# Input norm of a hybrid decoder layer: x loaded with features on partitions instead of transposed on TensorE

## What was changed

The host also passes x (own tiles, then those of the previous half) transposed, as `x_feat`, features on partitions: `x_feat[i][p, k*128 + t]` is feature k*128+p of token t of tile i. It takes the place of `xprev`; `x` stays for the residual. The steps become:

- NA: ScalarE squares a tile (fp32). For tiles 0 to 2 VectorE, for later tiles GpSimd, writes x times g in bf16 into one of three buffers `xg`.
- NR: VectorE sums the squares over the 16 feature blocks. NS: TensorE sums over the partitions with an fp32 product by ones, giving the sum of every token in every partition (and, for own tiles, one token on each partition). NB: ScalarE turns these into 1/rms.
- NH: VectorE multiplies `xg` by 1/rms into hT or hTp.
- V for block 0 takes `xg`, and ScalarE scales by 1/rms as it copies the bank out. The first two value products run in quarters of 4 matmuls, as their weights land, with filler matmuls between (VS).
- The first x loads wait for single weight loads instead of three; the loads of the first weights after the value weights follow tile 5's scaling on GpSimd.

```diff
+    for s in (("NA", 0), ("NR", 0), ("NS", 0), ("NB", 0), ("NH", 0), ("NA", 1), ("NR", 1), ("VS",), ("NB", 1), ("NH", 1), ("NA", 2), ("NR", 2)):
+        put(*s)
+    put("V", 0, 0)
+    put("V", 0, 1)
+    put_stat(2)
+    put("NA", 3)
+    for j in range(2, 9):
+        put_norm(j)               # NR j+1, NH j, NA j+2
         put("V", 0, j)
+        put_stat(j + 1)           # NS j+1, NB j+1
...
     # GpSimd (VectorE for i < 3)
+    def scaled(e, i, done):
+        g16 = cols[:, C_GPRE:C_GPRE + KC].unsqueeze(2).to_broadcast([P, KC, P])
+        e.wait_ge(x_in[i % 3], 16 * (i // 3 + 1))
...
+        if xg_prev[i] is not None:
+            e.wait_ge(ne_dve, xg_prev[i] + 1)
+            if xg_prev[i] < 9:
+                e.wait_ge(d_pe, d_no[("V", 0, xg_prev[i])] + 1)
+        e.tensor_tensor(out=xg[xg_of[i]], in0=xt[i % 3].rearrange("p (k t) -> p k t", k=KC), in1=g16, op=ALU.mult).then_inc(done, 1)
...
     # TensorE
+        def warm(n):
+            for _ in range(n):
+                e.matmul(out=pss[:, 0:P], lhsT=zero_bf, rhs=ones_bf, start=True, stop=True)
+        def stat(i):
+            e.wait_ge(nr_dve, i + 1)
...
+            ins = e.matmul(out=nst[i % 2][:, 0:P], lhsT=ones_ff, rhs=part[i % 2], start=True, stop=True)
+            if i < 9:
+                ins = e.matmul(out=nst[i % 2][:, P:P + 1], lhsT=part[i % 2], rhs=ones_f, start=True, stop=True)
+            ins.then_inc(ns_pe, 1)
-            if kind == "NT":
-                i = s[1]
-                e.wait_ge(nx_dve, i + 1)
-                if i >= 2:
-                    e.wait_ge(ne_dve, i - 1)
-                for k in range(KC):
-                    ins = e.transpose(out=tp[i % 2][:, k, :], in_=xn[i % 3][:, k * P:(k + 1) * P], identity=ident_bf)
-                ins.then_inc(nt_pe, 1)
+            if kind == "VS":
+                quarter(0, 0)
+                warm(16)
+                quarter(0, 1)
+                quarter(1, 0)
+                quarter(1, 1)
+                stat(1)
+                warm(8)
+                quarter(0, 2)
+                quarter(1, 2)
+                warm(16)
+                quarter(0, 3)
+                quarter(1, 3)
...
     # ScalarE
-                e.activation(out=xn[i % 3], in_=xt[i % 3], func=AF.Square, accum_out=g3[:, 0:1]).then_inc(n_act, 1)
+                if i >= 1:
+                    e.wait_ge(nr_dve, i)
+                e.activation(out=xsq.rearrange("p k t -> p (k t)"), in_=xt[i % 3], func=AF.Square).then_inc(sq_act, 1)
...
+                    e.activation(out=vN[0][:, s[2], :], in_=dps[bank_of[d_no[s]]], func=AF.Copy, scale=gstat[:, 2 * s[2] + 1:2 * s[2] + 2]).then_inc(v_act, 1)
...
     # VectorE
-                e.tensor_scalar(out=xn[i % 3], in0=xt[i % 3], scalar1=gstat[:, 3 * i + 2:3 * i + 3], scalar2=None, op0=ALU.mult).then_inc(nx_dve, 1)
+                e.tensor_reduce(out=part[i % 2], in_=xsq.rearrange("p k t -> p t k"), axis=mybir.AxisListType.X, op=ALU.add).then_inc(nr_dve, 1)
...
-                e.tensor_tensor(out=dst, in0=tp[i % 2], in1=g16.to_broadcast([P, KC, P]), op=ALU.mult).then_inc(ne_dve, 1)
+                e.tensor_tensor(out=dst, in0=xg[xg_of[i]], in1=rrow[i % 2].unsqueeze(1).to_broadcast([P, KC, P]), op=ALU.mult).then_inc(ne_dve, 1)
...
     # SyncE's queue
-            if i == 2:
-                for u in range(3):
-                    e.wait_ge(w_sem[u], 16)
+            if i in (2, 3):
+                e.wait_ge(w_sem[2 * i - 4], 16)
             if i >= 3:
-                e.wait_ge(nx_dve, i - 2)
+                e.wait_ge(sq_act, i - 2)
+                e.wait_ge(*xg_made(i - 3))
```

More of the change, by code:

```diff
@@ L44, in build_program @@
     x_d = din("x", (T, D))
-    xp_d = din("xprev", (TP, D))
+    xf_d = din("x_feat", (17, P, D))
     mem_d = din("mem", (256, D))
@@ L93, in build_program @@
     zero_bf = g0.at("zeros", (P, P), BF16)
+    ones_ff = g0.at("ones_ff", (P, P), F32)
     ones_f = g0.at("ones_f", (P, 1), F32)
@@ L157, in put_pf, with put_norm, put_stat @@
         put("PF", h, i)
[L159 to L164, removed]
+    def put_norm(i):
+        if i < 16:
+            put("NR", i + 1)
+        put("NH", i)
+        if i < 15:
+            put("NA", i + 2)
+    def put_stat(i):
+        if i < 17:
+            put("NS", i)
+            put("NB", i)
+    for s in (("NA", 0), ("NR", 0), ("NS", 0), ("NB", 0), ("NH", 0), ("NA", 1), ("NR", 1), ("VS",), ("NB", 1), ("NH", 1), ("NA", 2), ("NR", 2)):
[6 more added lines that the diff above has]
+        put_norm(j)
         put("V", 0, j)
[L166 to L169, removed]
+        put_stat(j + 1)
+    put("I")
+    put_norm(9)
+    put_stat(10)
     nt = 10
@@ L176, in build_program @@
             if b < 2 and nt < 17:
-                put("NT", nt)
-                put("NA", nt + 2)
+                put_norm(nt)
+                put_stat(nt + 1)
                 nt += 1
@@ L453, in build_program @@
     khp = [Region(181 + 2 * i, 183 + 2 * i).at("khp%d" % i, (P, 8, P), BF16) for i in range(4)]
-    xn = [Region(lo, lo + 4).at("xs%d" % i, (P, D), BF16) for i, lo in enumerate((181, 185, 202.5))]
+    xg = [Region(lo, lo + 4).at("xg%d" % i, (P, KC, P), BF16) for i, lo in enumerate((22, 202.5, 54))]
+    xsq = Region(181, 189).at("xsq", (P, KC, P), F32)
+    xg_of = [i % 3 if i < 9 else i % 2 for i in range(17)]
+    xg_prev = [max([j for j in range(i) if xg_of[j] == xg_of[i]], default=None) for i in range(17)]
+    part = [Region(11 + i, 12 + i).at("part%d" % i, (P, P), F32) for i in range(2)]
+    rrow = [Region(206.5, 207.75).at("rrow0", (P, P), F32), Region(207, 207.75).at("rrow1", (P, P), F32)]
     S0b = [Region(185 + i, 186 + i).at("S0b%d" % i, (P, 4, P), BF16) for i in range(2)]
@@ L525, in build_program @@
     with contextlib.ExitStack() as st:
-        tp = [st.enter_context(nc.psum_tensor("tp%d" % i, [P, KC, P], BF16))[:] for i in range(2)]
+        nst = [st.enter_context(nc.psum_tensor("nst%d" % i, [P, 512], F32))[:] for i in range(2)]
+        for i in range(2):
+            st.enter_context(nc.psum_tensor("over%d" % (20 + i), [P, 512], F32))
         dps = [st.enter_context(nc.psum_tensor("dps%d" % i, [P, 512], F32))[:] for i in range(2)]
@@ L556, in build_program @@
     x_in = [S("x_in%d" % i) for i in range(3)]
-    n_act, nx_dve, ne_dve, nt_pe = S("n_act"), S("nx_dve"), S("ne_dve"), S("nt_pe")
+    sq_act, xg_dve, xg_pool, nr_dve, ns_pe, nb_act, ne_dve = S("sq_act"), S("xg_dve"), S("xg_pool"), S("nr_dve"), S("ns_pe"), S("nb_act"), S("ne_dve")
     d_pe, v_act, pv_act, f_act, q_dve, pf_act, g_act, g_dve, go_dve = S("d_pe"), S("v_act"), S("pv_act"), S("f_act"), S("q_dve"), S("pf_act"), S("g_act"), S("g_dve"), S("go_dve")
@@ L579, in build_program @@
     gfin_in = S("gfin_in")
-    ident_in, cols_in, c_in, i_dve, i_act, i_pool = S("ident_in"), S("cols_in"), S("c_in"), S("i_dve"), S("i_act"), S("i_pool")
+    cols_in, c_in, i_dve, i_act, i_pool = S("cols_in"), S("c_in"), S("i_dve"), S("i_act"), S("i_pool")
     MM = [0]
@@ L624, in bank_free @@
         return g_dve, 3 * s[1] + s[2] + 1
+    xg_made = lambda i: (xg_dve, i + 1) if i < 3 else (xg_pool, i - 2)
+    nb_no = lambda i: 4 * min(i, 9) + 2 * max(i - 9, 0)
     tile_no = lambda hb, n: 9 * hb + (0 if n == 8 else n + 1)
@@ L655, in await_w @@
         return w_loads[i][0]
+    def scaled(e, i, done):
+        g16 = cols[:, C_GPRE:C_GPRE + KC].unsqueeze(2).to_broadcast([P, KC, P])
+        e.wait_ge(x_in[i % 3], 16 * (i // 3 + 1))
+        e.wait_ge(cols_in, 16)
+        if xg_prev[i] is not None:
[3 more added lines that the diff above has]
+        e.tensor_tensor(out=xg[xg_of[i]], in0=xt[i % 3].rearrange("p (k t) -> p k t", k=KC), in1=g16, op=ALU.mult).then_inc(done, 1)
     def pe_program(e):
@@ L684, in pe_program, with quarter @@
         hv = lambda hh: slice(hh * P, (hh + 1) * P)
+        def warm(n):
[3 more added lines that the diff above has]
+            e.wait_ge(nr_dve, i + 1)
+            if i >= 2:
+                e.wait_ge(nb_act, nb_no(i - 1))
+            ins = e.matmul(out=nst[i % 2][:, 0:P], lhsT=ones_ff, rhs=part[i % 2], start=True, stop=True)
+            if i < 9:
+                ins = e.matmul(out=nst[i % 2][:, P:P + 1], lhsT=part[i % 2], rhs=ones_f, start=True, stop=True)
+            ins.then_inc(ns_pe, 1)
+        def quarter(j, q):
+            key = uses[j][q]
+            w = await_w(e, f_loads[key])
+            w_done[f_loads[key]] = (d_pe, last_use[key] + 1)
+            e.wait_ge(*xg_made(j))
+            for k in range(4 * q, 4 * q + 4):
+                ins = e.matmul(out=dps[bank_of[j]], lhsT=xg[j][:, k, :], rhs=w[:, k % 4, :], start=(k == 0), stop=(k == KC - 1))
+            if q == 3:
+                ins.then_inc(d_pe, 1)
         def front(s):
             kind = s[0]
-            if kind == "NT":
-                i = s[1]
-                e.wait_ge(nx_dve, i + 1)
-                if i >= 2:
-                    e.wait_ge(ne_dve, i - 1)
-                for k in range(KC):
```

(109 more changed lines are left out.)

## The program it belongs to

```python
def rmsnorm(x, g):
    xf = x.astype(jnp.float32)
    y = xf * lax.rsqrt(jnp.mean(xf * xf, axis=-1, keepdims=True) + EPS)
    return (y * g.astype(jnp.float32)).astype(x.dtype)

h = rmsnorm(x, g_pre)                 # x: tokens x 2048
proj = h @ w_in                       # 2048 x 15360
c_val, c_glu, c_silu, hq, hf, hi, hog, aq, a_silu, gate_logits = split(proj)
# hi: the values v of the gated recurrence; hf: its forget gate; hq: its query
# then convolution, recurrence and attention branches, their projections,
# the gated merge, the output projection, residual and a final rmsnorm
```

## Baseline

| | us |
|---|---|
| median of 3 runs | 1603.15 (1602.91 to 1645.6) |
| span of the profiled execution, slowest core (3); its time beside that is not listed | 1598.8 |
| spans of the 8 cores | 1587.0 to 1598.8 |
| TensorE busy | 1546.7 (97%) |
| VectorE / ScalarE / GpSimd busy | 618.6 / 562.2 / 204.8 |
| TensorE busy in 0 to 20, 20 to 40, 40 to 60, 60 to 80 | 1.87, 13.37, 19.42, 17.36 |
| share of the DMA engines busy in the same stretches | 0.87, 0.85, 0.96, 0.90 |
| first value product: start, duration | 25.55, 6.55 |

### One profiled run, no edit

One profiled execution on the slowest core, in us unless ns is written; L12 is line 12 of the kernel. 1 busy time (PEld: TensorE's weight loads), 2 busy tenths in 40 slices (PEclk: granted clock), 3 DMA queues, 4 the chain that ended last, 5 costly groups with the idle time before them and its releaser, 6 DMA issues.

```text
span 1598.8 us, 29787 instructions; the slowest of 8 cores (1587.0 to 1598.8 us)
## 1 busy us (share of the span) xinstructions
PE 1546.7 (97%) x10436; PEld 911.1 (57%) x10436; DVE 618.6 (39%) x1076; ACT 562.2 (35%) x1164; POOL 204.8 (13%) x319
## 2 busy tenths in 40 slices
PE   3999999999999999999999999999999999999997
PEld 2555555566655667755555666666666666665443
DVE  2665533665442545454244422222222222222253
ACT  3555655675554355544233311111111111111222
POOL 0001000442431111111110001010000101101000
PEclk9999999999999999999999999999999999999999
DMA  8933531566678978779798254334343443536772
GB/s 215 271 92 53 94 67 27 138 135 140 149 178 173 192 130 139 129 147 176 140 153 134 47 113 73 67 63 76 60 78 62 68 72 60 99 67 127 163 246 97
DMA packets 69245, 188.19 MB, mean 118 GB/s; under 512 B 12368, under 2 KB 22864, under 8 KB 64336
## 3 DMA queue, kind: packets, MB, share of 16 engines
q0 software_dynamic: 39824, 118.51, 45.0%
q1 hardware_dynamic: 29280, 67.79, 13.4%
HBM read 278.86 MB, written 22.54 MB: 189 GB/s over the span
## 4 chain that ended last, share of the span: by engine, by line
PE 87%; DMA 6%; ACT 2%; DVE 2%; issue 2%; SPq 0%; POOL 0%; ACTq 0%; DVEq 0%; POOLq 0%
PE dps L662 82%; DMA wu<-wt 1%; DMA hgrn_s<-S0f 1%; DMA S0f<-shgrn 1%; DMA xt<-xprev 1%; DMA wu<-w_outt 1%; DMA U<-uph 1%; ACT xs L966 1%; DMA xt<-x 0%; PE asc L662 0%; PE aav L662 0%; PE pu L938 0%; PE sav L662 0%; PE tp L694 0%; PE ssc L822 0%
## 5 line engine op out<-in xcount | busy, mean ns | idle before, releaser
L662 PE MATMUL dps<-hT,wu 128*128 128x384 bf16 (+2 forms) x5376 | 924.5, 327 | 1.1 <-DVE qT L1311 0.9
L662 PEld LDWEIGHTS dps<-hT,wu 128*128 128x128 bf16 x5376 | 515.5, 98 | 348.8 <-issue 8.6
L1163 ACT ACTIVATE gt<-dps,cols 128x384 f32<-128x384 f32 x144 | 83.7, 581 | 464.4 <-PE dps L662 464.3
L1604 POOL DMA_DIRECT2D wu<-wt x136 | 74.3, 548 | 950.8 <-PE dps L662 834.6
L1516 DVE SCALAR_TENSOR_TENSOR tt<-gt,dps 128x384 f32<-128x384 f32 x96 | 53.2, 554 | 261.9 <-PE dps L662 261.9
L662 PE MATMUL dps<-wu,merged 128*128 128x512 bf16 x576 | 125.0, 379 | 2.5 <-DMA wu<-w_outt 1.6
L662 PEld LDWEIGHTS dps<-wu,merged 128*128 128x128 bf16 x576 | 56.1, 98 | 71.1 <-issue 3.9
L1514 DVE SCALAR_TENSOR_TENSOR acc<-gt,dps 128x384 f32<-128x384 f32 x48 | 26.6, 554 | 145.7 <-PE dps L662 145.7
L662 PE MATMUL dps<-wu,hT 128*128 128x512 bf16 x288 | 68.8, 394 | 3.9 <-DVE hT L1272 2.0
L662 PE MATMUL dps<-ob,wu 128*128 128x384 bf16 x384 | 70.3, 326 | 0.0
L662 PE MATMUL dps<-aconv,wu 128*128 128x384 bf16 x384 | 70.3, 326 | 0.0
(11 more groups left out here) (204 smaller groups left out, 1562.7 us busy)
## 6 DMA issues: line engine op xcount, KB each, us to landing
wu<-wt POOLq DMA_DIRECT2D x136, 512.0 KB, 6.8
wu<-w_proj POOLq DMA_DIRECT2D x48, 256.0 KB, 5.6
xt<-x SPq DMA_DIRECT2D x9, 1024.0 KB, 11.0
xr<-x SPq DMA_DIRECT2D x9, 1024.0 KB, 11.2
xt<-xprev SPq DMA_DIRECT2D x8, 1024.0 KB, 7.2
S0f<-shgrn SPq DMA_DIRECT2D x32, 256.0 KB, 4.1
hgrn_s<-S0f SPq DMA_DIRECT2D x32, 256.0 KB, 3.7
wu<-w_kv POOLq DMA_DIRECT2D x16, 512.0 KB, 9.3
```

Source lines behind the costliest of these rows:

```text
L662: ins = e.matmul(out=out, lhsT=l, rhs=r, start=(i == 0), stop=(i == n - 1))
L1163: e.activation(out=gt[n % 2], in_=dps[bank_of[d_no[s]]][:, 0:384], func=AF.Tanh, scale=0.5, bias=cols[:, C_BGATE + i * 16 + f:C_BGATE + i ...
L1604: e.dma_start(out=view, in_=src).then_inc(sem, 16)
```

## Forecast, written ahead of the run

The prediction took the input loads to bound the kernel where the change acts, with TensorE saturated later; 1603 us less 9 at the value products and 2 from later tiles gave 1592 us, 8 in 10 between 1582 and 1603.

## On the chip

The edit cost 2.8% of the run time.

The kernel became slower: 1652.2 us (median of 4, 1649.91 to 1656.24) against 1606.18 us, a ratio of 1.0282 (95% interval 1.0255 to 1.031), some 45 us. One of the four runs of the kernel before was in the chip's slower state (1645.6 us), and the ratio leaves it out. The forecast was 1592 us. Later runs stood beside a kernel before of 1599.5 and 1600.3 us, so kernels are compared by their ratios to it.

The account below looks back on a forecast made before the run.

Parts of the forecast that it names:

- VectorE's tile: Value products: VectorE needs about 4.6 us a tile against 3.6, including 2.29 us for the sum, no slower than the loads.
- The start: First value products: 0 and 1 end near 27 to 29 us, and 2 starts near 31, 11 us early.
- The value product of tile 8 and the product after it: Both done by the tile landing at 65.3 us, against 78.0 us before; 10 to 11 us gained, 2 to bubbles.
- the forecast gain: Whole kernel: 9 us at the value products plus 2 us from later tiles, taking 1603 to 1592 us.
- The later tiles: Seven further tiles save at most 9 us together; reductions ahead of sum products give most back, 2 us kept.
- Its pass: GpSimd's scaling pass, estimated as four times its 1.048 us for 512 columns: 4.2 us a tile.
- The feared doubling to 8.4 us: GpSimd's pass slows beside VectorE, starving fourteen tiles' products by some 3 us each: 1634 us; over 2% slower 0.03.

## Afterwards

### Why the prediction was wrong

**The main cause.** The forecast was 1592 us, a little faster; the kernel takes 1652.2 us against 1606.18. The main cause is the new sum of squares on VectorE, 3.62 us a tile with TensorE's sum product waiting for it in order. With that sum cut to one block of 16, and nothing else in the order or the waits changed, the first step behind all norm work (the first previous-half forget gate) came 33.5 us earlier (166.4 instead of 199.9 us), of 44.4 us lost by then, and the ratio to the kernel before fell from 1.0282 to 1.0079. With GpSimd's scaling pass cut to one block of 16 as well, it fell to 1.0004.

**The term that was mis-sized: VectorE's tile.** The forecast put the sum at 2.29 us, the duration of another pass over 2048 columns, and VectorE at 4.6 us a tile, no slower than the loads. The sum took 3.62 us and a tile 5.9 us; value products came 5.8 to 6.0 us apart, twice 7.4, instead of 4.5 to 5. The borrowed duration was for a pass that reads its columns side by side; the sum reads across the feature blocks, 512 bytes apart. With the squares written so that the sum reads neighbours, it took 2.28 us. The Trainium skill ("Vector Engine (DVE) Microarchitecture Reference", Measured stream behaviour on trn2) has 1.73 ns a column, not 1.05, for a two-source operation of which one source hops 4 KiB every element; as an estimate from that figure, 2048 columns take 3.5 us. The hops are 512 bytes here, and the trace's 3.62 us lies near it.

**The start, forecast 11 us early at the product of tile 2.** It was 5.8 us early (36.26 us against 42.03). Running the first two value products in quarters worked: they ended at 31.7 us instead of 41.1, though not at 27 to 29 as forecast. But the sum product of tile 2 stands ahead of the value product of tile 2, and TensorE waited 3.9 us for that sum; with the sum cut to a sixteenth this value product started at 31.0 us, where the forecast had it. The lead was then used up at the slower pace of the tiles, and the value product of tile 8 came 2.9 us late.

**The value product of tile 8 and the product after it, forecast as done when tile 9 lands at 65 us.** This step was wrong in the order, whatever the durations. The product after it, the first forget product, waits until tiles 0 to 8 are scaled into hT. In the new order the 1/rms of tile 8 stands behind the square of tile 9 on ScalarE, its scaling behind the sum of tile 9 on VectorE, and on TensorE the sum products of tiles 9 and 10 stand ahead of the forget product. Tile 8 was in hT at 81.9 us, but TensorE waited 10.2 us for the sum of tile 10 and started the forget product only at 91.0 us; by the medians of the cores that is 16.6 us later than before. What the place of tile 10's sum product costs in time is not shown, as no run moved it. With the sum and GpSimd's pass both cut to a sixteenth, the value product of tile 8 ran 17.6 us ahead of the kernel before, and at the forget product 5.4 us of lead were left on that core, 2.7 us by the medians. That is where the forecast gain goes even with nearly free passes: the DMA engines are full (0.99 and 1.02 busy) and tile 9 is squared only at 61.0 us, so tile 8 is in hT only at 66.7 us, and tile 10's sum product holds TensorE for another 3.2 us.

**The later tiles, forecast as 2 us gained.** From the first forget product to the first step behind all norm work the kernel took 110.7 instead of 82.9 us, 27.8 us more. The forecast saw that a sum stands just ahead of the product that needs it, but weighed only the one wait. The sum stands behind the gate's steps on VectorE, which wait for ScalarE, which waits for VectorE; one round of this, from one scaling into hTp to the next, took 12.4 us. Moving six of these sum products one product later gave 8.1 us of the 27.8 back, and cutting the sum to a sixteenth gave back 22.0 us (88.7 instead of 110.7 us).

**GpSimd.** Its pass was sized well: 3.9 us against 4.2. The feared doubling to 8.4 us did not come. What was missed is the other direction: VectorE's copies and operations with two inputs in SBUF that come up while it runs are held until it ends. A copy of 3 columns took 3.33 us instead of 0.17 and ended with GpSimd's pass. Cutting that pass alone gave 6.9 us at the first step behind the norm work, and 13.8 us once the sum was cheap, as the scaling into hT and GpSimd's pass then took turns at 5.62 us a tile. The Trainium skill says so ("SBUF — State Buffer", Who interferes with whom): a VectorE instruction in a 2-port mode or with two SBUF inputs and a GpSimd instruction that reads SBUF exclude each other, while a reduction never contends; the trace agrees, sums taking 3.6 us with and without GpSimd. The kernel before took one input of the same pass from PSUM and had no pass on GpSimd there.

**The clock.** TensorE was granted 0.66 to 0.92 of its full clock in the stretches from 20 to 160 us. Filler matmuls in its waits raised 0.83 to 0.96 to 1.00 from 100 to 160 us, and the time did not fall (ratio 1.0306). So the lower clock there came with the waiting and was not what cost the time.

**Once more in numbers:** 16.6 us up to the first forget product and 27.8 us behind it are 44.4 us, and later stages carry them to the end (45.4 us at the first output product). What stays open is the price of the spacing alone: the version that made the sum 2.28 us made the squares 3.70 us, and its time (ratio 1.026) cannot be told from that of the changed kernel.

### What to carry to other kernels

Take the duration of a new pass from one with the same access pattern, not only with the same number of columns, and add it to everything that its engine does per tile before calling the loads the limit. When a transposition is taken off the busiest engine, list what that engine now waits for, in its own order: here it lost 16 short transposes a tile and gained a wait for a load, a square and a sum. Follow each product's wait through the order of every engine: here the last step of a tile stood behind the load of the next one. GpSimd is no free third engine beside VectorE: when each of them runs a pass with two SBUF inputs, the passes take turns (2.29 us and 3.61 us alone, one pair every 5.62 us here).

### What the runs showed of the hardware

- A VectorE reduction of 2048 fp32 columns to 128 took 3.62 us with the 16 inputs of each output 512 bytes apart and 2.28 us with them side by side.
- ScalarE's square of 2048 fp32 columns took 1.91 us when it wrote them side by side and 3.70 us when it wrote them 64 bytes apart: moving the spacing from VectorE's read to ScalarE's write moved the cost to ScalarE.
- VectorE's 3-column copy took 0.17 us, and 3.33 us when a GpSimd pass had started just before it. When both engines had passes back to back, VectorE's grew from 2.29 to 5.50 us and GpSimd's from 3.61 to 5.26 us in the mean of three.
